# A hybrid decoder block on 8 cores: the first weight pieces joined with their columns of x, the table of constants loaded one slab earlier, and reciprocal roots by bits and Newton steps on VectorE

## The chip, the cores and the metric

The kernel runs on 8 cores of one Trainium2 chip, each with its own copy of the program and its own 128 of the 1,024 tokens (and the 128 before them, which it needs for the attention window and the convolution). The metric is the device time in microseconds of the slowest core. A profile gives one execution; its span runs from the first to the last instruction of a core.

## The reference

One layer, D = 1024, 1,024 tokens, F = 2816, everything in float32:

```
x = x + 0.5 * SwiGLU1(rms_norm(x, w1))        # SwiGLU: (silu(x Wg) * (x Wu)) Wd
h = rms_norm(x, w2);  p = h @ W_in            # conv channels B, C, v and heads q, k, v
y_c = (B * causal_conv3(C * v)) @ W_conv_out
q, k = rms_norm(q), rms_norm(k)               # per head of 64
y_a = sliding_window_attention(q, k, v, sinks) @ W_attn_out
g = sigmoid(h @ W_gate + b)
x = x + (g_c * y_c + g_a * y_a) @ W_out
x = x + 0.5 * SwiGLU2(rms_norm(x, w3))
rms_norm(x, w) = x * rsqrt(mean(x * x) + 1e-6) * w
```

Each rms_norm needs a reciprocal root. The kernel applies the factor late: it multiplies the weights with x times w, and scales the products by the factor of the row.

## The kernel before

**Work in pieces.** All weights stream from memory once, in 206 pieces of 128 x 1024 floats (512 KB), two of which make a slab (1 MB). The stream is cut by hand into stages: up1 (pieces 0 to 43, 11 chunks of 4 pieces: gate and up columns of the first SwiGLU), down1, the queries, keys and values, the conv and gate channels with attention between them, three output projections, up2 and down2. In this order every engine walks over the pieces.

**Each piece in two parts.** Matmuls run in fp32r, a shorter format, so ScalarE rounds a piece to `w_hi` (`split_hi`, L618), VectorE makes the rest `w_lo` (`split_lo`, L911), and TensorE forms hi x hi and lo x hi against `w_hi` (L329, L330), then hi x lo against `w_lo` (L333). In up1 a piece is 12 matmuls of 512 columns. The stationary side is x in two parts: `h` is made from columns of x by `h_hi` (L621) and `h_lo` (L920). The ring of `w_hi` and `w_lo` has 5 places (RING): ScalarE rounds piece p + 4 in its turn for piece p, and VectorE makes the rest of piece p + 3.

**What the first chunk hangs on.** At the start SP issues the loads in this order: `vec` (norm weights and the like), two halves of piece 0 (`tiles0`) each behind its 128 x 256 columns of x (`xt`), three times two columns of x and a piece, slabs 2 and 3, the rows of x (`x_rows`, twice 512 KB), slab 4, the table of constants `cst` (mask, identity, ones; 384 KB), slab 5 and so on. The slabs lie in 8 places (`raw`), and SP waits with slab s until the pieces of slab s - 8 have been split. The rows of x give the row factors of the first norm: ScalarE squares and sums them (`sum_squares`, L631), VectorE makes the mean (`variance`, L925), ScalarE takes the root (`square_root`, L636), VectorE makes the reciprocal with one Newton step (`rsqrt`, L933 to L937). With the factors in hand ScalarE applies Silu to chunk 0 (`silu`, L648), VectorE multiplies with the up half (`hidden`, L959), and TensorE transposes the product (`turn_hidden`, L361), so that it can be the stationary side in down1.

**The banks.** Chunk c uses banks 2(c % 2) and 2(c % 2) + 1, so chunk c + 2 may begin only when `hidden` has read chunk c: TensorE waits for `hid_made` ahead of piece 8. The transposes of chunk c - 1 stand ahead of the last piece of chunk c (`i == 3`): those of chunk 0 ahead of piece 7.

**The other three roots.** `row_factors(1, ...)` stands behind the fourth query piece and gives the factors of the second norm; `norm_keys` behind the fourth conv piece gives those of 16 query heads and 4 key groups (20 columns); `row_factors(2, ...)` stands in up2 behind its first piece. A function of ScalarE needs its table loaded: Sqrt, Silu, Exp and Sigmoid each cause a load (ACT_TABLE_LOAD) when the set in place lacks them. `settle` lets VectorE wait until its own last instruction has written.

## Time and profile before

| | us |
|---|---|
| median of 2 runs | 439.17 (438.92 to 439.42) |
| the profiled execution's own time | 439.39 |
| its span on the slowest core (core 7) | 437.5 |
| spans of the cores | 435.6 to 437.5 |
| TensorE (PE) busy | 420.6 |
| VectorE (DVE) busy | 294.7 |
| ScalarE (ACT) busy | 259.9 |
| moved by DMA | 112.48 MB, mean 257 GB/s |

The span is 1.9 us shorter than the execution's own time; the rest lies around the first and last instruction. In the timeline and in the chain of waits a row gives start, length, engine, line and the tensors, and in brackets how long the engine sat idle before and who released it. PEld is the weight load of TensorE, SPq the queue of SP that issues DMAs.

### The profile page before, as it was taken

The numbers are of one execution on the slowest core, as the hardware profiler recorded it, in microseconds if no ns is written. First come the engines' busy times: TensorE is split into PE (matmuls) and PEld (weight loads), VectorE is DVE, ScalarE is ACT, GpSimd is POOL, SyncE is SP. The second block draws the span as 40 slices with busy tenths as digits, with TensorE's granted clock in tenths as the row PEclk, the third lists the DMA queues.
The fourth block names the chain that finished last, engine by engine and source line by source line (L and its number), as shares of the span: only waits on it lengthen the run. The fifth ranks groups of instructions, "written<-read, shape, count | busy, mean of one in ns | idle before, by whom it ended". The sixth has DMA issues, their size and how long they took to land.

```text
span 437.5 us, 5748 instructions; the slowest of 8 cores (435.6 to 437.5 us)
## 1 busy us (share of the span) xinstructions
PE 420.6 (96%) x2090; PEld 348.2 (80%) x2090; DVE 294.7 (67%) x398; ACT 259.9 (59%) x374; POOL 9.4 (2%) x9
## 2 busy tenths in 40 slices
PE   3977999999999999999999999999999999999997
PEld 2766888888888888888799999987488788888885
DVE  2456555555555555555868777585599899999885
ACT  4576444444444433535976553446477998888753
POOL 0000000000000000000000101101000000000000
PEclk9996999999999999999999999999999999999999
DMA  7999997655555545454769999859799999999991
GB/s 192 312 325 337 334 322 235 192 192 187 192 174 181 208 175 195 145 207 166 246 187 303 279 288 302 274 216 302 246 291 330 341 336 329 343 336 340 321 327 77
DMA packets 17549, 112.48 MB, mean 257 GB/s; under 512 B 2032, under 2 KB 3056, under 8 KB 4592
## 3 DMA queue, kind: packets, MB, share of 16 engines
q1 hardware_dynamic: 17232, 111.06, 77.3%
q10 hardware_dynamic: 288, 1.05, 0.7%
q8 instruction: 17, 0.28, 0.3%
q14 instruction: 12, 0.10, 0.1%
HBM read 111.58 MB, written 0.52 MB: 256 GB/s over the span
## 4 chain that ended last, share of the span: by engine, by line
PE 85%; DMA 4%; DVE 3%; ACT 3%; SPq 2%; issue 2%; ACTq 0%; DVEq 0%
PE bank L329 23%; PE bank L330 23%; PE bank L333 23%; PE bank L347 12%; DMA x<-x_rows 4%; PE bank L361 4%; DVE w_lo L911 1%; PE bank L496 1%; ACT prob L631 1%; ACT h L737 0%; DVE h L920 0%; DVE x L992 0%; ACT w_hi L618 0%; SPq L272 0%; PE bank L473 0%
## 5 line engine op out<-in xcount | busy, mean ns | idle before, releaser
L911 DVE TENSOR_TENSOR w_lo<-raw,w_hi 128x1024 fp32r<-128x1024 f32 x158 | 190.7, 1234 | 52.5 <-ACT w_hi L618 51.0
L618 ACT ACTIVATE w_hi<-raw 128x1024 fp32r<-128x1024 f32 x157 | 163.8, 1059 | 95.2 <-PE bank L333 83.3
L329 PE MATMUL bank<-w_hi,h 128*128 128x512 f32 (+1 forms) x328 | 131.8, 404 | 7.5 <-ACT w_hi L667 7.1
L330 PE MATMUL bank<-w_hi,h 128*128 128x512 f32 (+1 forms) x328 | 127.6, 391 | 0.0
L333 PE MATMUL bank<-w_lo,h 128*128 128x512 f32 (+1 forms) x328 | 93.0, 390 | 0.3 <-DVE w_lo L911 0.3
L329 PEld LDWEIGHTS bank<-w_hi,h 128*128 128x128 f32 x328 | 62.8, 192 | 21.2 <-DVE h L920 7.7
L333 PEld LDWEIGHTS bank<-w_lo,h 128*128 128x128 f32 x328 | 61.6, 191 | 14.0 <-DVE w_lo L911 1.1
L330 PEld LDWEIGHTS bank<-w_hi,h 128*128 128x128 f32 x328 | 63.0, 192 | 11.1
L329 PE MATMUL bank<-w_hi,g_hi 128*128 128x512 f32 x164 | 64.8, 395 | 0.0
L330 PE MATMUL bank<-w_hi,g_lo 128*128 128x512 f32 x164 | 63.9, 389 | 0.0
L333 PE MATMUL bank<-w_lo,g_hi 128*128 128x512 f32 x164 | 47.0, 389 | 0.0
L347 PEld LDWEIGHTS bank<-h,raw 128*128 128x128 f32 x384 | 45.5, 190 | 1.2
L347 PE MATMUL bank<-h,raw 128*128 128x130 f32 x384 | 46.1, 274 | 0.0
L333 PEld LDWEIGHTS bank<-w_lo,g_hi 128*128 128x128 f32 x164 | 30.8, 188 | 6.5
L330 PEld LDWEIGHTS bank<-w_hi,g_lo 128*128 128x128 f32 x164 | 30.8, 188 | 6.4 <-issue 0.2
L329 PEld LDWEIGHTS bank<-w_hi,g_hi 128*128 128x128 f32 x164 | 30.8, 188 | 6.4 <-issue 0.2
L959 DVE SCALAR_TENSOR_TENSOR hid<-bank,rs,sil 128x256 f32<-128x256 f32 x33 | 14.9, 480 | 19.4 <-ACT sil L648 19.4
L967 DVE TENSOR_TENSOR g_lo<-bank,g_hi 128x512 fp32r<-128x512 f32 (+1 forms) x22 | 12.2, 554 | 19.8 <-ACT g_hi L655 19.8
L648 ACT ACTIVATE sil<-bank,rs 128x256 f32<-128x256 f32 x33 | 14.4, 471 | 17.9 <-PE bank L333 17.8
L911 DVE TENSOR_TENSOR w_lo<-more,w_hi 128x1024 fp32r<-128x1024 f32 x16 | 19.0, 1217 | 1.2 <-ACT w_hi L618 1.2
L618 ACT ACTIVATE w_hi<-more 128x1024 fp32r<-128x1024 f32 x16 | 16.8, 1060 | 4.6 <-DMA more<-w_slabs 2.5
L361 PE MATMUL bank<-cst,hid 128*128 128x128 f32 x74 | 12.4, 280 | 4.8 <-DVE hid L959 4.8
(108 smaller groups left out, 231.4 us busy)
## 6 DMA issues: line engine op xcount, KB each, us to landing
raw<-w_slabs SPq DMA_DIRECT2D x93, 1024.0 KB, 8.2
more<-w_slabs SPq DMA_DIRECT2D x8, 1024.0 KB, 21.4
raw<-w_pieces SPq DMA_DIRECT2D x3, 512.0 KB, 9.9
x<-x_rows SPq DMA_DIRECT2D x2, 512.0 KB, 16.9
x<-biases ACTq DMA_DIRECT2D x2, 512.0 KB, 7.0
xt<-x_t SPq DMA_DIRECT2D x3, 256.0 KB, 8.4
raw<-w_tiles SPq DMA_DIRECT2D x2, 256.0 KB, 5.2
out<-x SPq DMA_DIRECT2D x2, 256.0 KB, 4.4
```

The costliest lines, as they stand in the source:

```text
L329: pe.matmul(dst, hi, w_hi[:, slot, cols], start=first, stop=False)
L330: pe.matmul(dst, lo, w_hi[:, slot, cols], start=False, stop=False)
L333: last = pe.matmul(dst, hi, w_lo[:, slot, cols], start=False, stop=stop)
L347: last = pe.matmul(dst, stationary, moving, start=first, stop=stop)
L361: return pe.transpose(dst, src, ident)
L496: last = pe.matmul(bank[:, 4, :], val[:, b, kv * P:(kv + 1) * P], probs[:, PT0 + b * N:PT0 + (b + 1) * N], start=b == 0 and probs is g2_hi ...
L618: nc.scalar.activation(w_hi[:, ring(p), :], raw_piece(p), ACT.Copy).then_inc(hi_made, 1)
L631: nc.scalar.activation(scratch, src, ACT.Square, accum_out=ssq[:, stage, hf, b:b + 1])\
L648: nc.scalar.activation(sil[:, c % 2, b * HC:(b + 1) * HC], src, ACT.Silu, scale=rs[:, stage, own:own + 1]).then_inc(silu_done, 1)
L911: nc.vector.tensor_tensor(w_lo[:, ring(p), :], raw_piece(p), w_hi[:, ring(p), :].bitcast(F32), ALU.subtract).then_inc(lo_made, 1)
L959: nc.vector.scalar_tensor_tensor(out=hid[:, c % 2, b * HC:(b + 1) * HC], in0=src, scalar=rs[:, stage, own:own + 1], in1=sil[:, c % 2, b * ...
L967: nc.vector.tensor_tensor(lo[:, start:start + w], bank[:, 4 + c % 2, 0:w], hi[:, start:start + w].bitcast(F32), ALU.subtract).then_inc(hid ...
```

## The change

It has four parts.

1. **First pieces.** Each half of piece 0 comes with its 256 columns of x in one transfer of 128 x 768, and each of pieces 1 to 3 with its two blocks of columns in one of 128 x 1536: 5 transfers in the place of 10 and of the `xt` tensor. They lie at the starts of places 0 to 3, slabs 2 to 5 take places 4 to 7 and slabs 6 to 9 then wait for pieces 0 to 3 (split, and their columns used). `vec` is issued by ScalarE.
2. **Rows of x and table.** The rows of x stay between slabs 3 and 4 (each of the two blocks has a semaphore of its own now), and the table goes ahead of slab 4, from behind it.
3. **Roots.** `square_root` goes. VectorE makes the reciprocal root alone: a shift and a subtraction from a constant on the bits, then three Newton steps of three instructions. The first table that ScalarE loads is that of Silu.
4. **Chunk 0 later.** Its Silu moves from behind `split_hi(8)` in the turn of piece 4 to the turn of piece 5, its `hidden` from piece 4 to piece 5 (behind `split_lo(8)`), and its transposes from ahead of piece 7 to ahead of piece 9.

The queue of SP, before, from the fourth transfer of columns to slab 5 and on (ahead of these rows stand `vec`, four transfers for piece 0 and two for piece 1):

```order
L281 DMA xt<-x_t 128x2x256
L272 DMA raw<-w_pieces 128x1024
L281 DMA xt<-x_t 128x2x256
L272 DMA raw<-w_pieces 128x1024
L298 DMA raw<-w_slabs 128x2048 x2
L287 DMA x<-x_rows 128x1024 x2
L298 DMA raw<-w_slabs 128x2048
L289 DMA cst<-table 128x768
L298 DMA raw<-w_slabs 128x2048 x65
```

The same queue now, from its first transfer on:

```order
L286 DMA raw<-first 128x768 x2
L288 DMA raw<-w_pieces 128x1536 x3
L306 DMA raw<-w_slabs 128x2048 x2
L292 DMA x<-x_rows 128x1024 x2
L293 DMA cst<-table 128x768
L306 DMA raw<-w_slabs 128x2048 x66
```

Seven transfers now stand ahead of the rows of x, where 13 did, and slab 4 stands behind the table.

VectorE before, from the rests of pieces 3 to 7 over the first root (`nt`, `rs`) to the products of chunks 0 and 1 (`hid`):

```order
L911 TENSOR_TENSOR w_lo<-raw,w_hi 128x1024 x5
L925 TENSOR_SCALAR nt<-ssq 128x2
L933 RECIPROCAL nt<-nt 128x2
L934 TENSOR_TENSOR nt<-nt 128x2
L935 TENSOR_TENSOR nt<-nt 128x2
L936 TENSOR_SCALAR nt<-nt 128x2
L937 TENSOR_TENSOR rs<-nt 128x2
L959 SCALAR_TENSOR_TENSOR hid<-bank,rs,sil 128x256 x2
L911 TENSOR_TENSOR w_lo<-raw,w_hi 128x1024 x3
L967 TENSOR_TENSOR g_lo<-bank,g_hi 128x512
L959 SCALAR_TENSOR_TENSOR hid<-bank,rs,sil 128x256 x2
```

VectorE now, from the last of the three Newton steps on (the mean, two instructions on the bits and two steps like this one stand ahead):

```order
L934 SCALAR_TENSOR_TENSOR nt<-nt 128x2
L935 TENSOR_TENSOR nt<-nt 128x2
L936 SCALAR_TENSOR_TENSOR rs<-nt 128x2
L912 TENSOR_TENSOR w_lo<-raw,w_hi 128x1024
L962 SCALAR_TENSOR_TENSOR hid<-bank,rs,sil 128x256 x2
L912 TENSOR_TENSOR w_lo<-raw,w_hi 128x1024 x2
L962 SCALAR_TENSOR_TENSOR hid<-bank,rs,sil 128x256 x2
L912 TENSOR_TENSOR w_lo<-raw,w_hi 128x1024 x2
L970 TENSOR_TENSOR g_lo<-bank,g_hi 128x512
```

The rest of piece 8 (slab 4) has moved ahead of the first product of chunk 0, and the lower part of its transposes (`g_lo`) behind the product of chunk 1.

The diff, cut to its core:

```diff
-SILU_AT = {PPC * (c + 1): c for c in range(CHUNKS - 1)}
+XW = 2 * P
+SILU_AT = {PPC * (c + 1) + (c == 0): c for c in range(CHUNKS - 1)}
+TURN1_AT = {PPC * (c + 1) + (5 if c == 0 else 3): c for c in range(CHUNKS - 1)}
...
     if s < S_MORE:
-        return s % RAW, s - RAW if s >= RAW else None
+        return (s + HEAD) % RAW, s - RAW if s >= RAW + HEAD else None
...
-            sp.dma_start(vec[:, :], vectors).then_inc(vec_landed, 16)
             for k in range(2):
-                sp.dma_start(xt[:, k, :], x_t[k]).then_inc(xt_landed[k], 16)
-                sp.dma_start(raw[:, 0, k * N:(k + 1) * N], tiles0[k]).then_inc(tile_landed[k], 16)
+                sp.dma_start(raw[:, 0, k * (N + XW):(k + 1) * (N + XW)], first[k]).then_inc(tile_landed[k], 16)
             for i in range(1, 4):
-                sp.dma_start(xt[:, 2 * i:2 * i + 2, :], x_t[2 * i:2 * i + 2].rearrange("k p n -> p k n"))\
-                  .then_inc(xt_landed[i + 1], 16)
-                first_piece(i)
+                sp.dma_start(raw[:, i, 0:PIECE + 2 * XW], pieces0[i - 1]).then_inc(first_landed[i - 1], 16)
             for s in range(HEAD, SLABS):
                 if s == HEAD + 2:
                     for b in range(2):
-                        sp.dma_start(x[:, b, :], x_rows[b]).then_inc(rows_landed, 16)
-                if s == HEAD + 3:
+                        sp.dma_start(x[:, b, :], x_rows[b]).then_inc(rows_landed[b], 16)
                     sp.dma_start(cst[:, :], table).then_inc(table_landed, 16)
...
+                elif slot < 2 * HEAD:
+                    sp.wait_ge(*raw_free(slot))
+                    sp.wait_ge(h_ready, 2 * slot + 2)
...
-                    if i == 3 and c:
+                    if UP1 + c * PPC + i in TURN1_AT:
...
-                        turn_hidden(c - 1, 0, 2)
+                        turn_hidden(TURN1_AT[UP1 + c * PPC + i], 0, 2)
...
+            act.dma_start(vec[:, :], vectors).then_inc(vec_landed, 16)
             act.wait_ge(vec_landed, 16)
-            nc.scalar.activation(warm[:, :], vec[:, 0:1], ACT.Copy)
+            nc.scalar.activation(warm[:, :], vec[:, 0:1], ACT.Silu)
...
-                if p == PPC:
-                    silu(0, 0, 0, 2, PPC - 1)
                 if p == PPC - 1:
-                    act.wait_ge(rows_landed, 32)
                     for b in range(2):
+                        act.wait_ge(rows_landed[b], 16)
                         sum_squares(x[:, b, :], 0, 0, b, prob[:, :, :].rearrange("p a n -> p (a n)"))
-                    square_root(0, 2)
...
-                v, r, y, t = (nt[:, j, 0:cols] for j in range(4))
+                v, y, t = (nt[:, j, 0:cols] for j in range(3))
                 rsqrt.roots += 1
-                dve.wait_ge(root_ready, rsqrt.roots)
-                settle(nc.vector.reciprocal(y, r))
-                settle(nc.vector.tensor_tensor(t, y, y, ALU.mult))
-                settle(nc.vector.tensor_tensor(t, t, v, ALU.mult))
-                settle(nc.vector.tensor_scalar(t, t, -0.5, 1.5, ALU.mult, ALU.add))
-                nc.vector.tensor_tensor(dst, y, t, ALU.mult).then_inc(factors_ready, 1)
+                settle(nc.vector.tensor_scalar(y.bitcast(I32), v.bitcast(I32), 1, None, ALU.logical_shift_right))
+                settle(nc.vector.tensor_scalar(y.bitcast(I32), y.bitcast(I32), -1, MAGIC, ALU.mult, ALU.add))
+                for i in range(3):
+                    settle(nc.vector.scalar_tensor_tensor(out=t, in0=y, scalar=-0.5, in1=y, op0=ALU.mult, op1=ALU.mult))
+                    settle(nc.vector.tensor_tensor(t, t, v, ALU.mult))
+                    last = nc.vector.scalar_tensor_tensor(out=dst if i == 2 else y, in0=t, scalar=1.5, in1=y,
+                                                          op0=ALU.add, op1=ALU.mult)
...
```

## Rows read from the trace of the kernel before

**Rows 1.** The page: span, and busy time by engine.
```profile
span 437.5 us, 5748 instructions; the slowest of 8 cores (435.6 to 437.5 us)
...
PE 420.6 (96%) x2090; PEld 348.2 (80%) x2090; DVE 294.7 (67%) x398; ACT 259.9 (59%) x374; POOL 9.4 (2%) x9
```

**Rows 2.** Span and mean granted clock of one other core.
```profile
core 4: 436.7 us, clock 0.996
```

**Rows 3.** Chain of waits, 9 to 30 us: start us, us, what.
```profile
9.12 18.16 DMA x<-x_rows
...
28.49 1.15 ACT prob L631 x2
```

**Rows 4.** Timeline of PE, 29 to 44 us: start us, us, instruction [idle before].
```profile
29.24 1.07 PE L333 MATMUL bank<-w_lo,h 128*128 128x512 f32 x4
35.11 1.09 PE L361 MATMUL bank<-cst,hid 128*128 128x128 f32 x4 [4.80 <-DVE hid L959]
...
40.81 0.39 PE L329 MATMUL bank<-w_hi,h 128*128 128x512 f32 x1
...
43.53 0.39 PE L329 MATMUL bank<-w_hi,h 128*128 128x512 f32 x1
```

**Rows 5.** Timeline of PE on core 4: start of piece 9.
```profile
41.88 0.39 PE L329 MATMUL bank<-w_hi,h 128*128 128x512 f32 x1
```

**Rows 6.** Timeline of ACT, 32 to 34 us.
```profile
32.22 1.28 ACT L648 ACT_TABLE_LOAD   x1
33.51 0.84 ACT L648 ACTIVATE sil<-bank,rs 128x256 f32<-128x256 f32 x2
```

**Rows 7.** Timeline of SP: issue of slab 4.
```profile
9.60 0.71 SPq L298 DMA_DIRECT2D raw<-w_slabs  x1
```

**Rows 8.** DMA issues, slab 4: count, KB, us to landing.
```profile
raw<-w_slabs SPq DMA_DIRECT2D x1, 1024.0 KB, 20.3
```

**Rows 9.** Windows: length, busy by engine, PEclk, DMA share, GB/s.
```profile
5.00:20.00 15.00, 12.91 (x42) 9.58 (x43) 8.24 (x12) 8.18 (x13) 0.00 (x0) 1.00 1.01 300
20.00:30.00 10.00, 9.69 (x43) 7.62 (x41) 4.89 (x5) 6.67 (x9) 0.00 (x0) 1.00 0.99 334
30.00:33.00 3.00, 0.31 (x2) 0.00 (x0) 0.82 (x5) 2.87 (x4) 0.00 (x0) 1.00 1.03 316
33.00:36.00 3.00, 0.89 (x5) 0.92 (x6) 1.91 (x3) 2.99 (x5) 0.00 (x0) 0.61 0.98 339
```

**Rows 10.** The page's costliest groups: count | busy, mean ns | idle before.
```profile
L911 DVE TENSOR_TENSOR w_lo<-raw,w_hi 128x1024 fp32r<-128x1024 f32 x158 | 190.7, 1234 | 52.5 <-ACT w_hi L618 51.0
L618 ACT ACTIVATE w_hi<-raw 128x1024 fp32r<-128x1024 f32 x157 | 163.8, 1059 | 95.2 <-PE bank L333 83.3
...
L959 DVE SCALAR_TENSOR_TENSOR hid<-bank,rs,sil 128x256 f32<-128x256 f32 x33 | 14.9, 480 | 19.4 <-ACT sil L648 19.4
```

**Rows 11.** Timeline of DVE, the second root, 213 to 215 us.
```profile
213.52 0.17 DVE L933 RECIPROCAL nt<-nt 128x2 f32<-128x2 f32 x1 [0.27 <-ACT nt L636]
...
214.51 0.23 DVE L1039 TENSOR_SCALAR diag<-cst,rs 128x2 f32<-128x2 f32 x1
```

**Rows 12.** Timeline of PE, 216 to 217 us.
```profile
216.11 0.73 PE L333 MATMUL bank<-w_lo,h 128*128 128x512 f32 x2 [0.32 <-DVE w_lo L911]
...
216.96 0.39 PE L329 MATMUL bank<-w_hi,h 128*128 128x256 f32 x1
```

**Rows 13.** Timeline of DVE, behind the third root.
```profile
232.58 0.43 DVE L1068 TENSOR_TENSOR prob<-prob,qk_rs 128x256 f32<-128x256 f32 x1
```

**Rows 14.** Timeline of PE: the transposes of the keys.
```profile
233.84 0.38 PE L361 MATMUL bank<-cst,prob 128*128 128x128 f32 x2
```

**Rows 15.** Timeline of DVE, the fourth root, 345 to 347 us.
```profile
345.50 0.17 DVE L933 RECIPROCAL nt<-nt 128x1 f32<-128x1 f32 x1 [0.65 <-ACT nt L636]
...
346.47 4.63 DVE L911 TENSOR_TENSOR w_lo<-raw,w_hi 128x1024 fp32r<-128x1024 f32 x4
```

**Rows 16.** Timeline of PE, 347 us.
```profile
347.75 0.73 PE L333 MATMUL bank<-w_lo,h 128*128 128x512 f32 x2
```

More of the change, by code:

```diff
@@ L15 @@
 F32R = mybir.dt.float32r
+I32 = mybir.dt.int32
 ALU = mybir.AluOpType
@@ L35 @@
 EPS = 1e-6
+MAGIC = 0x5F3759DF
 NEG = -1e30
@@ L113, in raw_slot, with block_program @@
     if s < S_MORE:
-        return s % RAW, s - RAW if s >= RAW else None
+        return (s + HEAD) % RAW, s - RAW if s >= RAW + HEAD else None
     i = (s - S_MORE) % (RAW + MORE)
     return (RAW + i, s - RAW - MORE if s >= S_MORE + RAW + MORE else None) if i < MORE else (
-        (S_MORE + i - MORE) % RAW, s - RAW - MORE)
+        (S_MORE + HEAD + i - MORE) % RAW, s - RAW - MORE)
 SIGMOID_AT = {S0 + 3 * STEP + 4: 0, S0 + 3 * STEP + 5: 1, S0 + 3 * STEP + 6: 2, YC + 1: 3}
-def block_program(nc, x_rows, x_t, tiles0, pieces0, slabs, table, vectors, biases, out):
+def block_program(nc, x_rows, first, pieces0, slabs, table, vectors, biases, out):
     with ExitStack() as ctx:
@@ L146, in block_program @@
         O0, M0 = D, 2 * D
-        with nc.sbuf_tensor("xt", [P, KT, 2 * P], F32) as xt:
-            pass
         with nc.sbuf_tensor("more", [P, MORE, 2 * PIECE], F32) as more:
@@ L173, in block_program @@
         qk_rs = sb("qk_rs", [P, 20])
-        nt = sb("nt", [P, 4, 20])
+        nt = sb("nt", [P, 3, 20])
         mx = sb("mx", [P, 2, 4])
@@ L193, in block_program @@
         table_landed, vec_landed = sem("table_landed"), sem("vec_landed")
-        rows_landed, bias_landed = sem("rows_landed"), sem("bias_landed")
-        xt_landed = [sem(f"xt_landed{k}") for k in (0, 1, 2, 4, 6)]
+        rows_landed, bias_landed = [sem(f"rows_landed{b}") for b in range(2)], sem("bias_landed")
         stored = [sem(f"stored{i}") for i in range(2)]
@@ L256, in raw_piece, with in_two, x_cols @@
         def raw_piece(p):
+            if p == 0:
+                return raw[:, 0, 0:2 * (N + XW)].rearrange("p (k n) -> p k n", k=2)[:, :, 0:N]
+            if p < 2 * HEAD:
+                return raw[:, p, 0:PIECE]
             return raw_slab(p // 2)[:, p % 2 * PIECE:(p % 2 + 1) * PIECE]
+        def in_two(ap):
+            return ap.rearrange("p (k n) -> p k n", k=2)
+        def x_cols(k):
+            at = k * (N + XW) + N if k < 2 else PIECE + k % 2 * XW
+            return raw[:, k // 2, at:at + XW]
         def turned(start):
@@ L688, in _ @@
                     nc.scalar.activation(mask_r[:, :], cst[:, T_MASK:T_MASK + N], ACT.Copy).then_inc(consts_rounded, 1)
-                if c and i == 3:
-                    hidden_hi(c - 1, 0, 2)
+                if p in TURN1_AT:
+                    hidden_hi(TURN1_AT[p], 0, 2)
                 if p == PPC:
@@ L979, in _ @@
                 c, i = (p - UP1) // PPC, p % PPC
-                if p in SILU_AT and p > PPC:
+                if p in SILU_AT and p > PPC + 1:
                     hidden(0, SILU_AT[p], 0, 2)
@@ L984, in _ @@
                     row_factors(0, 2, 2)
+                if p == PPC + 1:
                     hidden(0, 0, 0, 2)
-                if c and i == 3:
-                    hidden_lo(c - 1, 0, 2)
+                if p in TURN1_AT:
+                    hidden_lo(TURN1_AT[p], 0, 2)
             def x_half(hf, b, src, factor, done):
@@ L1313 @@
         x_rows = np.ascontiguousarray(rows[c:c + 2])
-        x_t = np.ascontiguousarray(x_rows.reshape(2 * P, KT, P).transpose(1, 2, 0))
-        maps.append({"x_rows": x_rows, "x_t": x_t, "w_tiles": tiles0, "w_pieces": pieces0, "w_slabs": slabs,
+        x_t = x_rows.reshape(2 * P, KT, P).transpose(1, 2, 0)
+        first = np.ascontiguousarray(np.concatenate([tiles0, x_t[:2]], axis=2))
+        pairs = x_t[2:].reshape(3, 2, P, XW).transpose(0, 2, 1, 3).reshape(3, P, 2 * XW)
+        pieces0 = np.ascontiguousarray(np.concatenate([stream[1:2 * HEAD], pairs], axis=2))
+        maps.append({"x_rows": x_rows, "first": first, "w_pieces": pieces0, "w_slabs": slabs,
                      "table": consts, "vectors": vectors, "biases": biases})
```

45 lines of the change are left out of this document (19 added, 26 removed).

## The prediction, made before the changed kernel ran

> **What bounds the kernel now.** I read the page first: TensorE is busy 420.6 of 437.5 us [rows 1]. Little can be won from what any engine does; only the places where TensorE stands still, or runs at the lower clock, can give time back. The chain of waits shows the one large place. It goes from the rows of x, which land at 9.12 + 18.16 = 27.28 us, through the two squares, which end at 28.49 + 1.15 = 29.64 [rows 3], over the root and a table load to Silu at 33.51 [rows 6], and to the transposes of chunk 0 at 35.11. Ahead of these TensorE sat idle for 4.80 us [rows 4]. The windows add the clock: it was granted in full from 30 to 33 us and 0.61 of full on average from 33 to 36 [rows 9]. So it fell to the lower level (1.2 GHz) during the pause, but only after some 2.7 us of it; and piece 7 then ran so slowly that piece 8 began at 40.81 and piece 9 at 43.53, which is 2.72 us for a piece at full clock [rows 4]. Third come the DMAs: until 30 us they are busy all the time (share 1.01 and 0.99), at 300 GB/s from 5 to 20 us and at 334 from 20 to 30 [rows 9]. Slab 4, issued at 9.60 [rows 7], lands 20.3 us later, at 29.9 [rows 8].
>
> Core 7 is the slowest, yet core 4 is only 0.8 us shorter [rows 1, 2] and began piece 9 1.65 us earlier, at 41.88 [rows 5]. A gain at the start therefore has to be worked out for both.
>
> **The change, part by part.** All of the start's gain is decided by one question: when can TensorE begin piece 8? It waits there for both products of chunk 0, because it writes the same banks. Before, they came first and the transposes stopped piece 7; now piece 7 runs ahead of the wait, and piece 8 is what waits.
>
> The new order puts slab 4 into that wait. Both the Silu of chunk 0 (behind the rounding of piece 8 on ScalarE) and its product (behind the rest of piece 8 on VectorE) stand behind slab 4's landing, and slab 4 now stands behind the table. The steps:
>
> - Table: 384 KB, 0.393 MB at 334 GB/s, are +1.2 us on slab 4.
> - Issue: the first large transfer no longer stands behind `vec`. An issue of SP takes up to 0.71 us [rows 7]; I take 0.4 (0 to 0.7).
> - Throughput: the pieces and columns now come in rows of 3 and 6 KB, where 1, 2 and 4 KB were. The most that can be won is the gap to the rate of the slabs with their 8 KB rows: 15 us x (334 - 300) GB/s = 0.51 MB, or 1.5 us. I take 1.1, since 6 KB is near 8 (bounds 0 and 1.5).
>
> Slab 4 lands at 29.9 + 1.2 - 0.4 - 1.1 = 29.6 us (bounds 28.9 and 31.1), about where it did.
>
> Behind the landing: rounding 1.06, rest 1.23, two products of 0.48 [rows 10] and 0.15 for handing over, so 3.4 us. ScalarE's side is shorter: 1.06 and then the 1.6 us that lie between the start of Silu and the transposes (33.51 to 35.11) [rows 4, 6]. Piece 8 begins at 29.6 + 3.4 = 33.0.
>
> The factors are not late for this. The rows of x land 1.5 us earlier, at 25.8; squares until 27.0 (the first block need not wait for the second now); the mean and eleven instructions of VectorE. Five such steps took from 213.52 to 214.51, 0.20 each [rows 11], so the root takes 11 x 0.2 = 2.2 and Silu could start at 29.4. The rounding of piece 8 ends at 30.7. The two tables that ScalarE no longer loads (1.28 each [rows 6]) and the third step of Newton cost or give nothing here: slab 4 is later than both.
>
> Does TensorE pause before piece 8? The tail of piece 6 began at 29.24 [rows 4], 0.91 from its end (4 x 0.227), so piece 7 could have begun at 30.15. Weights that land 1.1 to 1.5 us earlier carry that to about 29.0 (piece by piece the columns now cost ScalarE 0.9 us behind the same landing, which eats some of it for pieces 1 to 3 but not for slabs 2 and 3). Piece 7 ends at 31.7, and the pause is 33.0 - 31.7 = 1.3 us. The clock stood 2.7 us of pause in the row above, so I let it stay up.
>
> Piece 9 begins at 33.0 + 2.7 + 0.4 for the transposes, which now lie there = 36.1. On core 7 that is 43.53 - 36.1 = 7.4 us earlier, on core 4 it is 41.88 - 36.1 = 5.8. Spans without more: 437.5 - 7.4 = 430.1 and 436.7 - 5.8 = 430.9; core 4 decides. From piece 9 on to the end of down1 TensorE has no waits in the chain, so this is carried whole. The shallower start of the ring costs nothing: slabs 6 to 9 are issued when pieces 0 to 3 are split (10 to 20 us), and the DMAs have over 10 us of work queued.
>
> **The other three roots.** There ScalarE's two steps were hidden or short, and VectorE gets six more instructions in its queue, with the rest of a weight piece behind them.
>
> - Second: before, the mean ended 0.27 ahead of 213.52, at 213.25, and the next work began at 214.51; now at 213.25 + 2.2 = 215.45, so +0.95 [rows 11]. The rest behind it is what TensorE waited for at 216.11, and the piece after it starts at 216.96 [rows 12]; only 0.39 us of that delay fits in, since the tail needs 0.46 before the next piece, which in turn waited for other columns. Cost 0.55 (0.3 to 1.0).
> - Third (20 columns): no wait for ScalarE in it, so 6 x 0.2 = +1.2. The product with the keys would begin at 232.58 + 1.2 = 233.8 and end at 234.2 [rows 13]; the transposes of the keys began at 233.84 [rows 14]. Cost 0.35 (0 to 0.7).
> - Fourth: the mean ended 0.65 ahead of 345.50, at 344.85, the four rests followed at 346.47; now 344.85 + 2.2 = 347.05, +0.6 [rows 15]. The first of them ended at 346.47 + 1.2 = 347.7, and TensorE took it at 347.75, without slack [rows 16]. Cost 0.55 (0.2 to 0.8).
>
> Together +1.45 us. If a step is dearer on VectorE, all three grow.
>
> **Sum.** 430.9 + 1.45 = 432.35 span, + 1.9 us outside it as in the profiled execution (439.39 against 437.5) = 434.25. That execution was 0.2 above the median of the runs shown, so 434.1 us: 5.1 us or 1.2% faster. A measurement of this kernel tells about 2% (8.8 us) from no change, so this is within it.
>
> **A rule against the change.** Of the DMA rate the windows say 300 GB/s while the short rows move and 334 afterwards [rows 9]. The Trainium skill (DMA: Bandwidth & Descriptors, Specifications) puts the smallest transfer for the full rate at 512 B. By that rule rows of 1 KB already run at line rate, and longer rows bring nothing; the first rival below is this case, and the trace here leans against it but can't separate the rows' length from the start's other losses.
>
> **Rivals.**
> - The larger transfers bring no rate. The 34 GB/s are then a loss of the start itself. Slab 4 lands at 29.9 + 1.2 - 0.4 = 30.7, piece 8 starts at 34.1: 435.2 us. For it: the first 5 us are as slow whatever is asked; against it: the rate rises in step with the row length.
> - The pause stays long enough for the clock. Slab 4 at 31.1 gives a pause of 2.8 us, where the clock fell before. Piece 8 then takes 5.0 instead of 2.7 us, as piece 7 did (35.11 to 40.81 less the transposes): 434.1 + 1.5 + 2.2 = 437.8.
> - The wait is hidden. If slab 4 lands at 28.3 or before, TensorE goes from piece 7 to 8 without a pause: 434.1 - 1.3 = 432.8. For it: the start's ramp may gain as well; against it: it needs all of the 1.5 us and more.
> - Slower than before: VectorE's small steps. The dependent chain on bits and Newton steps has forms that no row shows in it (integer shift, and three-operand steps on 2 columns). At s us a step the three late roots cost 33 x (s - 0.2) more. Against a gain of 5.1 us the point is s = 0.35. At the 0.48 us of the dearest nearby row (a three-operand step on 256 columns [rows 10]) it would be 434.1 + 9.2 = 443.3. Against it: 0.16 to 0.17 busy for every small step, 0.20 from start to start [rows 11].
> - The move of the transposes does nothing by itself: piece 8 needed `hid_made` anyway. That holds, and the sum has it: what the move gives is piece 7's 2.7 us ahead of the wait, not a wait less.
>
> **How the numbers follow.** My forecast 0.50; no rate 0.22; hidden 0.16; clock falls 0.08; slower 0.02; the rest elsewhere within 2%. The range is 432.0 to 437.4: below, the hidden wait with 0.8 less for the late roots; above, no rate with dearer roots or most of the clock's case. Faster by over 2% (under 430.4) would need the late roots to cost nothing and more: 0.02. Within 2% 0.96, slower by over 2% 0.02.
>
> **What would show it.** Right: slab 4 landing near 29.6; the rest of piece 8 directly behind its rounding, then the two products, and piece 8 on TensorE behind them at 33; a pause of 1 to 2 us with the clock at full; five small steps of VectorE still 0.20 apart; TensorE idle or late by half a microsecond at the second and the fourth root. Wrong: TensorE waiting in pieces 1 to 4 longer than before (columns and weights landing together), a fall of the clock at 33 us, a wait of piece 8 for the factors instead of slab 4, or rests of pieces that stay behind through up2, where VectorE has little idle time.

## The result, and the profile after

| | before | after |
|---|---|---|
| median | 439.49 us (438.92 to 440.4, 10 runs) | 435.13 us (433.74 to 436.82, 11 runs) |
| profiled execution | 439.39 us | 434.05 us |
| span of its slowest core | 437.5 (core 7) | 432.2 (core 0) |

The ratio is 0.9902 (95% interval 0.9884 to 0.9921): 4.4 us or 1.0% faster, inside the range and 1.0 us above the 434.1 forecast. The interval excludes no change, but the gain is under the 2% that the prediction named as what such a measurement tells from none. On the chips of the experiments below all executions of the kernel before and some of the others ran in a slower state (456 to 494 us, with a lower granted clock on some of the cores); these are left out, no ratio against the kernel before is given there, and the changed kernel was run again as the reference.

The page after, against [rows 1], and two cores, against [rows 2]:

```profile
span 432.2 us, 5761 instructions; the slowest of 8 cores (430.8 to 432.2 us)
...
PE 417.9 (97%) x2090; PEld 345.7 (80%) x2090; DVE 299.0 (69%) x422; ACT 253.1 (59%) x366; POOL 9.4 (2%) x9
```

```profile
core 0: 432.2 us, clock 1.000
...
core 4: 431.9 us, clock 0.999
```

TensorE is busy 2.7 us less for the same 2,090 matmuls. These are piece 7 and the transposes ahead of it, which ran at the lower clock before: together they took 5.7 us (35.11 to 40.81 [rows 4]), and at full clock a piece takes 2.72 and the four transposes 0.35 (35.27 to 35.62 below).

The chain of waits after, 0 to 37 us (start, length, what), against [rows 3]:

```profile
6.33 22.80 DMA raw<-w_slabs
29.15 1.07 ACT w_hi L626
30.30 0.71 DVE w_lo L912
31.01 0.43 issue
31.45 0.88 DVE hid L962 x2
32.37 0.50 PE bank L337
```

The chain is the one that the prediction wrote down: slab 4, its rounding, its rest, the two products of chunk 0, piece 8. TensorE around it, against [rows 4], then ScalarE and VectorE of the same core:

```profile
30.54 1.07 PE L341 MATMUL bank<-w_lo,h 128*128 128x512 f32 x4
32.37 0.50 PE L337 MATMUL bank<-w_hi,h 128*128 128x512 f32 x1 [0.76 <-DVE hid L962]
...
35.27 0.60 PE L369 MATMUL bank<-cst,hid 128*128 128x128 f32 x4
35.62 0.48 PE L337 MATMUL bank<-w_hi,h 128*128 128x512 f32 x1
```

```profile
29.15 1.06 ACT L626 ACTIVATE w_hi<-raw 128x1024 fp32r<-128x1024 f32 x1 [3.05 <-DMA raw<-w_slabs]
30.12 0.83 ACT L652 ACTIVATE sil<-bank,rs 128x256 f32<-128x256 f32 x2
```

```profile
28.31 0.16 DVE L936 SCALAR_TENSOR_TENSOR rs<-nt 128x2 f32<-128x2 f32 x1
30.30 1.23 DVE L912 TENSOR_TENSOR w_lo<-raw,w_hi 128x1024 fp32r<-128x1024 f32 x1 [1.83 <-ACT w_hi L626]
```

The pause of 4.80 us ahead of piece 7 [rows 4] is one of 0.76 ahead of piece 8; on the other cores it is 0 to 0.96. The factors were there at 28.5, 0.7 us before slab 4. Piece 9 begins at 35.62, where it began at 43.53. The windows, against [rows 9]:

```profile
0.00:5.00 5.00, 0.00 (x0) 0.00 (x0) 0.02 (x1) 2.03 (x4) 0.73 (x5) 1.00 0.67 181
5.00:20.00 15.00, 12.91 (x46) 9.78 (x47) 9.08 (x13) 8.83 (x14) 0.00 (x0) 1.00 0.98 291
20.00:30.00 10.00, 10.00 (x46) 8.29 (x45) 5.93 (x16) 5.21 (x8) 0.00 (x0) 1.00 0.99 331
30.00:33.00 3.00, 2.24 (x11) 1.53 (x10) 2.70 (x4) 1.89 (x4) 0.00 (x0) 1.00 1.03 303
33.00:36.00 3.00, 3.00 (x17) 2.47 (x16) 1.67 (x2) 2.33 (x4) 0.00 (x0) 1.00 0.95 339
```

The clock (third figure from the right) stays at full. The rate (last figure) has not risen from 5 to 20 us, where the prediction put the gain: 291 now, 300 before. It has risen in the first 5 us, to 181 GB/s on this core; the same window of the kernel before was

```profile
0.00:5.00 5.00, 0.00 (x0) 0.00 (x0) 0.00 (x0) 1.49 (x2) 0.73 (x5) 1.00 0.40 69
```

The late roots, VectorE at the second one (against [rows 11]) and TensorE around the waits behind the second, third and fourth (against [rows 12, 14, 16]):

```profile
205.36 0.17 DVE L925 TENSOR_SCALAR nt<-ssq 128x2 f32<-128x2 f32 x1
205.56 0.17 DVE L931 TENSOR_SCALAR nt<-nt 128x2 int32<-128x2 int32 x1
...
207.53 0.16 DVE L936 SCALAR_TENSOR_TENSOR rs<-nt 128x2 f32<-128x2 f32 x1
```

```profile
207.64 0.39 PE L338 MATMUL bank<-w_hi,h 128*128 128x512 f32 x1
209.33 0.73 PE L341 MATMUL bank<-w_lo,h 128*128 128x512 f32 x2 [1.30 <-DVE w_lo L912]
...
210.02 0.27 PE L338 MATMUL bank<-w_hi,h 128*128 128x256 f32 x1
...
224.88 1.95 PE L355 MATMUL bank<-h,raw 128*128 128x130 f32 x16
227.21 0.44 PE L369 MATMUL bank<-cst,prob 128*128 128x128 f32 x2 [0.38 <-DVE prob L1072]
227.48 1.96 PE L355 MATMUL bank<-h,raw 128*128 128x130 f32 x16
...
341.70 0.73 PE L341 MATMUL bank<-w_lo,h 128*128 128x512 f32 x2 [0.49 <-DVE w_lo L912]
```

The same matmuls at the second and the third root in the kernel before:

```profile
215.41 0.39 PE L330 MATMUL bank<-w_hi,h 128*128 128x512 f32 x1
...
217.18 0.28 PE L330 MATMUL bank<-w_hi,h 128*128 128x256 f32 x1
...
232.05 1.95 PE L347 MATMUL bank<-h,raw 128*128 128x130 f32 x16
...
234.06 1.96 PE L347 MATMUL bank<-h,raw 128*128 128x130 f32 x16
```

From the mean to the last step are eleven steps of 0.20 us, integer ones and three-operand ones alike (0.21 on the 20 columns of the third root). TensorE now waits 1.30, 0.38 and 0.49 us there, where it waited 0.32 at the second root [rows 12] and not at the others. These waits are not the cost, because the matmuls behind a wait can follow more closely. The cost is read between two matmuls around the wait:

- Second root: 215.41 to 217.18 before, 1.77 us; 207.64 to 210.02 now, 2.38 us. Cost 0.61, though the wait grew by 0.98.
- Third root: 232.05 to 234.06 before, 2.01 us; 224.88 to 227.48 now, 2.60 us. Cost 0.59.
- Fourth root: from the last matmul ahead of the wait to the one behind the tail, 347.40 to 348.32 before, 0.92 us; 340.82 to 342.27 now, 1.45 us. Cost 0.53.

Together 1.73 us, and on the other cores each of the three differs from this by less than 0.1.

One thing on core 0 stands in no step of the prediction. In down2 ScalarE waits for slabs, and TensorE's pieces there stretch from 1.36 to 1.5 us:

```profile
418.64 2.01 ACT L626 ACTIVATE w_hi<-more 128x1024 fp32r<-128x1024 f32 x2 [1.21 <-DMA more<-w_slabs]
```

From VectorE's product with the keys (L1072, L1068 before) to TensorE's end core 0 takes 202.3 us, where six other cores take 201.5; core 4 takes 201.9. Before, it was core 4 that was late there (202.5, against 201.7 on six cores).

The sum for core 0 then closes. The tail of piece 9 stood at 45.34 on core 7 before and stands at 37.56, 7.78 us earlier (its first matmul, 43.53 and 35.62, now overlaps the transposes): 437.5 - 7.78 + 1.73 + 0.8 = 432.25.

### The profile page after: what moved, and what is told of

It is laid out like the page before. It is cut to its first block, busy times and chain, and to the rows that moved or that the text cites. A ratio compares the mean times of both kernels' runs of the same rounds, so it can differ in the third digit from the quotient of the medians.

```text
span 432.2 us, 5761 instructions; the slowest of 8 cores (430.8 to 432.2 us)
## 1 busy us (share of the span) xinstructions
PE 417.9 (97%) x2090; PEld 345.7 (80%) x2090; DVE 299.0 (69%) x422; ACT 253.1 (59%) x366; POOL 9.4 (2%) x9
## 4 chain that ended last, share of the span: by engine, by line
PE 63%; DMA 17%; DVE 12%; issue 3%; ACT 3%; SPq 1%; DVEq 0%; ACTq 0%
PE bank L341 16%; PE bank L337 16%; PE bank L338 16%; DMA more<-w_slabs 12%; PE bank L355 10%; DVE w_lo L912 7%; DMA raw<-w_slabs 5%; PE bank L369 3%; ACT w_hi L626 1%; DVE h L920 1%; DVE hid L962 1%; PE bank L504 1%; DVE x L996 0%; PE bank L481 0%; PE bank L480 0%
## 5 line engine op out<-in xcount | busy, mean ns | idle before, releaser
L341 PE MATMUL bank<-w_lo,h 128*128 128x512 f32 (+1 forms) x328 | 91.9, 386 | 1.8 <-DVE w_lo L912 1.8
L337 PEld LDWEIGHTS bank<-w_hi,h 128*128 128x128 f32 x328 | 62.1, 189 | 20.8 <-DVE h L920 8.2
L338 PEld LDWEIGHTS bank<-w_hi,h 128*128 128x128 f32 x328 | 62.3, 190 | 11.0
L796 ACT ACTIVATE cv<-cv,vec 128x128 f32<-128x128 f32 x8 | 3.2, 403 | 23.2 <-DVE cv L1094 23.2
```

The costliest lines, as they stand in the source:

```text
L337: pe.matmul(dst, hi, w_hi[:, slot, cols], start=first, stop=False)
L338: pe.matmul(dst, lo, w_hi[:, slot, cols], start=False, stop=False)
L341: last = pe.matmul(dst, hi, w_lo[:, slot, cols], start=False, stop=stop)
```

## The experiments

Each kernel is the changed one with the edit shown. Theory: the gain lies in the start, in three parts (earlier data, piece 7 ahead of the wait, the clock kept), and the late roots give 1.5 to 2 us of it back. The kernels ran on three chips, four on each (one chip: the changed kernel again, the order as before, the loads alone, both; another: the table, roots 2 to 4, all roots, Silu first; the third: two steps, the two ways of cutting the first transfers, half of the last slabs). The start and the late roots are therefore compared by the spans of the cores that kept the clock (medians), which are 430.7 for the changed kernel on one chip and 431.0 on another (the half slabs below, same path up to down2).

**The changed kernel again** (no edit).

> The changed kernel once more, so that the others of this call can be read against it on the same chip. Median 434 to 436 us; spans of the cores 430.8 to 432.2 us as before where the clock stays at full, and in some of the executions one or more cores at a mean clock of 0.995 and some 2 us longer, because TensorE's pause ahead of piece 8 (0 to 1 us in the profile) lies near the point at which the clock falls.

Median 435.64 us (433.42 to 436.41). Seven cores at full clock took 430.3 to 431.3, core 1 took 433.3 at 0.995. Its TensorE, and the windows of it (columns as above):

```profile
32.71 0.65 PE L337 MATMUL bank<-w_hi,h 128*128 128x512 f32 x1 [2.07 <-DVE hid L962]
33.15 0.63 PE L338 MATMUL bank<-w_hi,h 128*128 128x512 f32 x1
```

```profile
30.00:33.00 3.00, 0.93 (x4) 0.48 (x3) 2.36 (x4) 2.68 (x5) 0.00 (x0) 0.98 1.00 347
33.00:36.00 3.00, 3.00 (x8) 2.32 (x8) 2.98 (x5) 2.96 (x5) 0.00 (x0) 0.50 1.01 363
```

Slab 4 landed at 29.49 on this core and at 28.1 to 28.8 on the other seven. The pause grew to 2.07 us, the granted clock went to 0.50 (the 1.2 GHz level) and the matmuls of piece 8 start 0.43 us apart instead of 0.23. This is the rival of the falling clock, on one core. Among the twelve executions of the changed kernel beside the kernel before, eight have one to three cores at 0.995 or 0.996, and take 434.5 to 436.8 us; the four without take 433.7, 434.1, 434.2 and 435.1. (One of the twelve, 435.5, is not among the 11 of the table.)

**Order of chunk 0 as before**, loads and roots as changed.

```diff
-SILU_AT = {PPC * (c + 1) + (c == 0): c for c in range(CHUNKS - 1)}
-TURN1_AT = {PPC * (c + 1) + (5 if c == 0 else 3): c for c in range(CHUNKS - 1)}
+SILU_AT = {PPC * (c + 1): c for c in range(CHUNKS - 1)}
+TURN1_AT = {PPC * (c + 1) + 3: c for c in range(CHUNKS - 1)}
...
                 split_hi(p + AHEAD)
+                if p == PPC:
+                    silu(0, 0, 0, 2, PPC - 1)
```

(and `hidden` of chunk 0 behind the root, ahead of the rest of piece 8)

> The changed kernel with the order of chunk 0 as it was: Silu of chunk 0 behind the rounding of piece 8, its product behind the root and ahead of the rest of piece 8, its transposes ahead of piece 7. Loads and roots stay as changed. Theory: the transposes need Silu behind the rounding of slab 4 (ends 30.2), two Silus and a product, so they start at about 31.7, while piece 6 ends at about 29.2: a pause of 2.5 us ahead of piece 7, with 2.7 us of piece 7 still to do behind it, so piece 9 begins about 1.7 us later than with the change (35.9), and more where the clock falls, which I expect on several cores (0.991 to 0.996). Median 436 to 439. Rival: the order gives nothing, piece 8 needs the product in any case; then 434 to 436 as the changed kernel.

Median 436.56 (436.01 to 436.83), on the same chip as the changed kernel's 435.64. Core 2:

```profile
31.42 0.63 PE L369 MATMUL bank<-cst,hid 128*128 128x128 f32 x4 [2.68 <-DVE hid L964]
```

The pause is back ahead of piece 7, 1.86 to 2.97 us on the eight cores. Four cores lost the clock and took 434.1 to 434.9; the four others 432.0 to 432.7. Against the 430.3 to 431.3 of the changed kernel that is 1.6 us for running piece 7 ahead of the wait, as expected, and the shorter pause keeps the clock on most cores. The rival falls.

**The loads alone**, roots and order as before. The recorded text says that the table went ahead of slab 4; in the kernel that ran it stood behind, as in the kernel before, so slab 4 lands about a microsecond earlier in it than the text assumes.

```diff
                     for b in range(2):
                         sp.dma_start(x[:, b, :], x_rows[b]).then_inc(rows_landed[b], 16)
+                if s == HEAD + 3:
                     sp.dma_start(cst[:, :], table).then_inc(table_landed, 16)
```

(with the edit above, and `square_root` on ScalarE for all four roots as in the kernel before)

> Only the loads as changed (first pieces with their columns in one transfer each, the table ahead of slab 4, the norm weights issued by ScalarE); roots and the order of chunk 0 as in the kernel before. Theory: the squares end at 26.1 instead of 29.6, the root and two table loads follow, and Silu now waits for the rounding of slab 4 (30.2), so it starts at about 30.2 plus a table load of 1.3 = 31.5 instead of 33.5, the transposes at 33.1 instead of 35.1. The pause ahead of piece 7 is about 4 us, the clock falls on every core (0.991 to 0.996). Late roots as before (1.5 us less than with the change). Median 436 to 438: loads alone give 2 to 3 of the 4.4 us. Rival: the loads give all of the gain, 433 to 435.

One execution, 436.06 us; its cores took 431.4 to 434.2, with seven of eight clocks at 0.991 to 0.996. ScalarE on core 0, then TensorE on core 1:

```profile
27.77 1.06 ACT L627 ACTIVATE w_hi<-raw 128x1024 fp32r<-128x1024 f32 x1 [0.72 <-DMA raw<-w_slabs]
28.84 1.28 ACT L657 ACT_TABLE_LOAD   x1
30.14 0.84 ACT L657 ACTIVATE sil<-bank,rs 128x256 f32<-128x256 f32 x2
```

```profile
31.86 1.09 PE L370 MATMUL bank<-cst,hid 128*128 128x128 f32 x4 [3.76 <-DVE hid L971]
```

Silu starts at 30.14 and not 31.5, since slab 4 came at 27.77. The pause is 2.8 to 3.8 us where it was 4.0 to 4.8. The loads alone are worth some 3.4 us (439.49 to 436.06, one execution and on two chips), more than the 2 to 3 expected. What the rest of the change adds depends on the core: the median core takes 432.9 here and 430.8 in the changed kernel on the same chip, 2.1 us less, but the slowest core, which makes the time, takes 434.2 here and 433.3, 434.3, 434.5 and 431.6 there. In the times the rest is therefore under 1 us net (436.06 against 435.64): the order gives, the late roots and the table's place take.

**The table behind slab 4**, nothing else. (The same edit alone.)

> The changed kernel with the table of constants behind slab 4 again. Theory: slab 4 lands 1.2 us earlier (28.0 instead of 29.1), the rest of piece 8 and the products of chunk 0 with it, TensorE has no pause or at most 0.3 us before piece 8, span 0.5 to 0.9 us shorter, fewer runs with a fall of the clock. Rival (landing isn't FIFO, or the table is what the transposes then wait for): slab 4 lands at 29 all the same, or a wait at piece 9.

432.4, 434.05 and 434.26 us; in the profile, the first of them, cores 429.7 to 430.6, and no wait of piece 8 for the products. In the other two executions one and two cores have a mean clock of 0.996 and take 432.3 to 432.5, so clock falls have not gone. Slab 4's rounding starts at 27.16 (median of the cores) against 28.41 in the changed kernel run again, 1.25 us, and against 28.05 and 28.09 in the two kernels of the same chip with the table ahead (the next one, and all four roots on ScalarE), 0.9 us. The prediction had +1.2. Only 0.8 us reach the spans (429.9 against 430.7, medians), because the pause there was only 0 to 1.0 us where the clock was kept.

**Roots 2 to 4 on ScalarE again**, the first stays on VectorE.

```diff
+            def square_root(e, cols):
+                act.wait_ge(var_ready, e + 1)
+                nc.scalar.activation(nt[:, 1, 0:cols], nt[:, 0, 0:cols], ACT.Sqrt).then_inc(root_ready, 1)
```

> The changed kernel with the second, third and fourth root as before (Sqrt on ScalarE, reciprocal and one Newton step on VectorE); the first root stays on VectorE. Theory (the late roots cost 1.6 us because VectorE gets six more steps of 0.2 us each ahead of rests that TensorE takes without slack): TensorE's wait at the second root falls from 1.30 to 0.3 us, the waits at the third and fourth go, span 1.5 us shorter, 1.2 to 1.8. Rival (that time is lost to something else, such as the earlier stream): same time, waits stay.

Median 433.6 us. Seven cores 428.5 to 429.2, against 430.3 to 431.3: 1.9 us by the medians. (Core 3 had slab 4 at 30.92 and a pause of 3.05; it took 431.4.) TensorE at the second root:

```profile
207.77 0.73 PE L341 MATMUL bank<-w_lo,h 128*128 128x512 f32 x2 [0.36 <-DVE w_lo L920]
```

The 1.30 are 0.36 again, and all three stretches around the waits are as long as before the change (1.80 us at the second root on core 0, where it was 1.77). The three late roots on VectorE cost 1.73 us on TensorE and 1.9 by the spans of two chips, not 1.45.

**Two Newton steps instead of three.** The factors are then less exact.

```diff
-                for i in range(3):
+                for i in range(2):
```

> The changed kernel with two Newton steps in place of three, in all four roots (a factor with about 5e-6 relative error). Three small dependent steps of 0.21 us go from each root: 0.62 us. Theory: at the first root nothing changes (the factors are ready before slab 4 lands); at the second and the fourth TensorE's wait for the rest of a piece shortens by up to 0.62 (1.30 and 0.49 us waits become 0.7 and 0), at the third its 0.38 goes. Sum: 1.3 to 1.5 us shorter, spans of undisturbed cores 429.3 to 429.9 against 430.3 to 431.2; median 433 to 434.5. This gives about the same as ScalarE's roots (1.5 to 2). Rival: the late roots cost nothing by their length and ScalarE's roots gave 2 us for another reason; then no change in the spans.

Median 432.76 (431.47 to 434.57). Seven cores 428.5 to 429.3, 1.7 us less than with three; core 7 had slab 4 at 30.01, a pause of 2.18, a clock of 0.996 and 432.0 us. The sum expected was 1.3 to 1.5. Nine late steps of 0.20 are 1.8 us: nearly every one is on the path. TensorE's 1.30 at the second root became

```profile
207.99 0.73 PE L341 MATMUL bank<-w_lo,h 128*128 128x512 f32 x2 [0.71 <-DVE w_lo L912]
```

So it is the length of VectorE's chain, and nothing else about ScalarE's roots.

**All four roots on ScalarE**, order and loads as changed.

> The changed kernel with all four roots as before, so that two table loads stand around the first. Theory: at the late roots 1.5 us shorter as in the kernel with only these; at the start the second load (Silu) falls between the rounding of piece 8 and Silu, 1.28 us behind slab 4's landing: piece 8 begins at about 33.1 instead of 32.4 and the pause grows to 1.5 us or more, where some cores lose the clock. Span 0 to 1 us shorter than the changed kernel's in a core without a fall, the median about the same, 434 to 436. Rival (the first root on VectorE gives nothing): median as low as with the late roots alone changed.

The theory's 434 to 436 is missed, and the rival's low median came: 431.48, 432.4 and 432.51 us, cores 428.9 to 429.7, pauses 0.54 to 0.86 (core 7: 1.54), no clock lost. Core 7:

```profile
28.56 1.06 ACT L626 ACTIVATE w_hi<-raw 128x1024 fp32r<-128x1024 f32 x1 [0.68 <-DMA raw<-w_slabs]
29.64 1.28 ACT L656 ACT_TABLE_LOAD   x1
30.93 0.84 ACT L656 ACTIVATE sil<-bank,rs 128x256 f32<-128x256 f32 x2
```

The load of Silu's table lies behind the rounding, and there VectorE is busy with the rest of piece 8 for 1.23 us; the load of Sqrt's lies in the wait for slab 4. Two loads of 1.28 on ScalarE cost 0.5 us of span (429.3 against 428.8, medians). So with the new order the first root on VectorE is worth 0.5 us a core. The times don't show it (433.6 with only the late roots on ScalarE): two of those four executions had a core with a lower clock and one had slab 4 at 30.92, while here slab 4 came by 28.56 on all cores of the profile and no execution had a lower clock.

**Silu and product of chunk 0 ahead of slab 4's turn**, transposes still ahead of piece 9.

```diff
-SILU_AT = {PPC * (c + 1) + (c == 0): c for c in range(CHUNKS - 1)}
+SILU_AT = {PPC * (c + 1): c for c in range(CHUNKS - 1)}
...
-                if p == PPC + 1:
```

> The changed kernel with chunk 0's Silu ahead of the rounding of piece 8 and its product ahead of the rest of piece 8; the transposes stay ahead of piece 9. Theory (piece 8 waits for the products of chunk 0, and these only for slab 4 because of the order): Silu starts as the factors are there, at 28.6 us, ahead of slab 4's landing; the pause of TensorE before piece 8 (0.4 to 1.0 us in six of eight cores) goes, the clock falls on no core in any run, span 0.8 us shorter in the profile, and the median 1 to 2 us lower, since the runs between 434.5 and 436.8 lose their clock falls. Rival (piece 8 needs slab 4 rounded anyway, so the wait stays): same pause, now for w_hi of piece 8.

Median 432.27 (431.95 to 432.53), the closest set of all; cores 429.5 to 430.7, every clock at 0.999 or 1.000 in the profile. Tail of piece 7, then of piece 8:

```profile
30.46 1.07 PE L341 MATMUL bank<-w_lo,h 128*128 128x512 f32 x4
33.18 1.07 PE L341 MATMUL bank<-w_lo,h 128*128 128x512 f32 x4
```

They are 2.72 us apart: no pause, and so on seven cores. Core 6 shows the rival: slab 4 came at 29.91 there, and piece 8 waited for its rounding,

```profile
31.11 0.47 PE L337 MATMUL bank<-w_hi,h 128*128 128x512 f32 x1 [0.46 <-ACT w_hi L626]
```

The factors were ready before slab 4 in the changed kernel, and Silu stood behind slab 4 for nothing. That order costs 0.6 us directly (430.1 against 430.7, medians) and some 3 in the median of the times, on two chips and where 1 to 2 were expected: piece 8 could begin 3.2 us behind slab 4's landing, and now 1.2 us behind it (29.91 to 31.11), so a late slab has 2 us of room.

**Both**: this order, and roots 2 to 4 on ScalarE.

> The changed kernel with Silu of chunk 0 ahead of the rounding of piece 8 and its product ahead of the rest of piece 8 (transposes stay ahead of piece 9), and roots 2 to 4 by ScalarE's Sqrt as in the kernel before; the first root stays on VectorE. The two edits lie in different places, so their gains should add: 432.3 (order alone) less 1.5 to 2 for the roots = 430.5 us, spans 428 to 429, no pause ahead of piece 8 and full clock on all cores. Rival: the gains are the same gain (both only keep the clock up), then 432.3.

Median 431.11 (430.58 to 431.59), against 435.64 for the changed kernel on the same chip: 4.5 us or 1.0% faster. Cores 428.1 to 428.6 and 429.8, no wait of piece 8 on any core. By the spans the gains add (430.1 to 428.35, medians, 1.75 us for the roots); by the medians of the times the roots give 1.2 of the 1.5 to 2 expected. It is the fastest kernel of the study.

**Columns apart**: the joining undone. Each of the first five transfers is two again, at the same places.

```diff
-                sp.dma_start(raw[:, i, 0:PIECE + 2 * XW], pieces0[i - 1]).then_inc(first_landed[i - 1], 16)
+                for cut in (slice(PIECE, PIECE + 2 * XW), slice(0, PIECE)):
+                    sp.dma_start(raw[:, i, cut], pieces0[i - 1][:, cut]).then_inc(first_landed[i - 1], 16)
```

> The changed kernel with only the joining undone: each of the first five transfers is two again, first the columns of x, then the weights, at the same places and with the same bytes (10 issues; rows of 1 and 2 KB, 2 and 4 KB in the place of 3 and 6 KB). Theory: the start is bound by the queue of SP, which needs 0.4 to 0.85 us to issue one transfer and can't hand over small ones as fast as the DMAs move them; so slab 2 is issued about 2.5 us later than with the change (3.07), the DMAs move some 110 to 130 GB/s in the first 5 us instead of 181, and slab 4, the squares and piece 9 come 0.7 to 1.2 us later. Median 435.5 to 437. Rival, the step of the prediction: the length of the rows sets the rate from 5 to 20 us; then the window from 5 to 20 us shows it (291 GB/s falls by 10 or more). Rival: neither, 434 to 436 with slab 4 at 29.1 as before.

433.81, 433.93 and 434.51 us, cores 430.5 to 432.0. The windows of core 0:

```profile
0.00:5.00 5.00, 0.00 (x0) 0.00 (x0) 0.00 (x0) 1.49 (x2) 0.73 (x5) 1.00 0.60 123
5.00:20.00 15.00, 13.40 (x45) 10.35 (x46) 9.46 (x13) 9.64 (x15) 0.00 (x0) 1.00 0.98 312
```

The theory and the first rival miss; the second rival, neither, is nearest. The first 5 us do move less (123 GB/s), since SP issues slab 2 at 6.17 and not at 3.07; but the next 15 us move more (312), and slab 4 is rounded from 28.71 on (median), where two kernels with the joined loads on this chip have 28.71 (the half slabs below) and 28.38 (two steps). Counted to 20 us, core 0 has moved 5 x 123 + 15 x 312 = 5.3 MB here and 5 x 181 + 15 x 291 = 5.3 MB in the changed kernel, where core 7 had 5 x 69 + 15 x 300 = 4.8 MB before. Rows of 1 to 4 KB are as fast as rows of 3 and 6 KB. Joining the transfers gives at most 0.3 us at slab 4 and in the spans (431.3 against 431.0).

**By partitions**: the same ten issues, as two halves of 64 partitions each.

```diff
+                for cut in (slice(0, P // 2), slice(P // 2, P)):
+                    sp.dma_start(raw[cut, i, 0:PIECE + 2 * XW], pieces0[i - 1][cut, :]).then_inc(first_landed[i - 1], 16)
```

> The changed kernel with each of the first five transfers as two halves of 64 partitions: 10 issues again, but the rows keep their 3 and 6 KB. If the number of issues sets the start (theory), slab 4 lands as late as with the columns apart, within 0.3 us, and the first 5 us move as little. If the length of the rows sets it, slab 4 lands as with the change (29.1) and the first 5 us move about 180 GB/s. An issue of half the descriptors may also take less of SP's time; then it lies between the two. Median 434 to 437.

Median 436.6 (436.24 to 436.89), cores 432.4 to 435.0. Core 0:

```profile
0.00:5.00 5.00, 0.00 (x0) 0.00 (x0) 0.00 (x0) 1.49 (x2) 0.73 (x5) 1.00 0.59 101
5.00:20.00 15.00, 11.10 (x38) 8.14 (x39) 7.76 (x12) 7.69 (x14) 0.00 (x0) 1.00 1.01 273
```

Slab 4 is 2.0 us later than with the columns apart (30.75 against 28.71), with the same number of issues and longer rows. All three expectations miss. So neither the number nor the row length decides; what differs is that each transfer spans 64 partitions and not 128.

**Half of the last slabs.** Of the last 20 slabs only the first half is loaded; the products there work on what the place held.

```diff
+                cut = slice(0, PIECE if s >= SLABS - 20 else 2 * PIECE)
```

> The changed kernel, but of the last 20 slabs only the first half (one of two pieces) is loaded, the second half of the computation there works on what the place held before. It asks whether the last 60 us wait for memory. Theory: core 0 (201.2 us from the product with the keys to the end) and core 4 lose their 0.8 and 0.4 us over the other cores (200.4), since ScalarE's roundings no longer wait for slabs; the other cores stay; median 0 to 0.8 us under the changed kernel, 434 to 435.5. Rival: the memory delays every core by more than the waits show, then all cores are 1 us shorter or more. Second rival: no effect, the 0.8 us come from something else.

Median 433.27 (433.19 to 434.65). ScalarE has no wait for a slab left in the last 38 us, and all eight cores take 201.5 or 201.6 us from the product with the keys to the end. But so do the cores of the changed kernel run again (201.5, one core 201.7) and those with the columns apart on this chip (201.5 or 201.6), with all slabs loaded. The delay of core 0 was not there to be removed, so this run doesn't test it. That it was memory rests on ScalarE's waits for slabs in the profile where it occurred. What the run does show is that the other cores lose nothing to memory at the end.

## Why the prediction was right, and where it was not

**The chain at the start: right.** Behind slab 4 come rounding, rest and two products: forecast 3.4 us, measured 3.22 (29.15 to 32.37). Piece 8 was put at 33.0 and piece 9 at 36.1; they came at 32.37 and 35.62. The factors were not late, and piece 7 did move ahead of the wait, as the experiment with the old order shows (1.6 us and the clock).

**Slab 4 at 29.6: near in size, wrong in a cause.** It came at 29.15 here, and between 28.05 and 28.71 (medians of the cores) in the other profiles with these loads. The table's +1.2 measured 0.9 to 1.25. The two terms for earlier data, 0.4 for the issue and 1.1 for throughput, were too small together: with the table behind it slab 4 landed at 27.1 where it had landed at 29.9 (medians), and in the profile above the two terms must have been 29.9 + 1.2 - 29.1 = 2.0 us. The throughput term was put on longer rows from 5 to 20 us. There the rate did not rise, and with the columns apart at most 0.3 us is lost: this is the step that failed. By the Trainium skill (DMA: Bandwidth & Descriptors, Specifications) 512 B are enough for the full rate, and the runs agree in that rows of 1 to 4 KB moved 312 GB/s where rows of 3 and 6 KB moved 291. The prediction weighed that rule and leaned the wrong way. Its rival on that rule, though, would have had slab 4 at 30.7; that it names 435.2 us, next to the measured 435.13, is chance.

**Where the earlier data come from: only bounded.** With the loads as changed, joined or not, the rows of x are squared by 25.4 to 26.0, against 29.0 before (medians of the cores): 3.0 to 3.6 us earlier, where the prediction had 2.6 (29.64 to 27.0 on core 7). Its two terms are both there. The second block of rows landed at 26.65 and now lands at 24.6, 2.0 us earlier for 1.5; and the squares end 1.4 us behind it instead of 2.4, since the first block need not wait for the second. Of the differences left for the landing, `vec` no longer heads SP's queue (0.44 us: the next issue began at 1.18, now the first at 0.74), the columns of two blocks come as one row of 2 KB instead of two of 1 KB, and they lie elsewhere. They weren't run one by one, and what each gives stays open. So does whether rows of 1 KB were slower than those of 2 KB.

**The pause: right in kind, but the clock's rival was under-priced.** Forecast 1.3 us with the clock kept; the profile has 0 to 0.96, since the wait ended 0.6 us sooner. The prediction gave the falling clock 0.08 as a case of a late slab on all cores. But the time is that of the slowest of eight, and one core with slab 4 a microsecond later is enough. In the profiles of this study pauses up to 1.9 us never cost the clock, those from 2.0 to 3.1 did on some cores and not on others, all longer ones did. "The clock stood 2.7 us" held only for the one row that it was read from. This fits the median, 1 us above the forecast, and the four executions without it, 434.3 on average.

**The late roots: right in mechanism, one term too small.** Forecast 0.55 + 0.35 + 0.55 = 1.45, measured 0.61 + 0.59 + 0.53 = 1.73, and 1.9 in the spans by putting ScalarE back. At the second root the delay of 0.95 came (TensorE's wait grew by 0.98), and the "0.39 us of that delay" did fit in behind it: 0.37. The mis-sized term is the third root. There the product with the keys stood 3.03 us behind the mean (229.55 to 232.58) and stands 4.34 behind it (222.38 to 226.72), 1.31 us more instead of 1.2, as steps on 20 columns take 0.21; the transposes began 0.07 us behind the product's end, which the sum had at nothing, and the matmuls behind them 0.05 later than they used to. The price of a step held, and the rival of dearer steps fell.

**Which core decides: wrong.** Core 4 was to decide; core 0 did in the profile, by 0.8 us of waits for slabs in down2, a term that the sum hadn't got. Core 4 itself took 431.9 and not 432.35. So the slowest core's 432.2, next to the forecast of 432.35, is in part luck: the start was 0.4 us better on core 7's path (7.78 for 7.4), the late roots 0.3 dearer, and the 0.8 stood in no sum.

**What to carry to other kernels.** When a wait for data can't be removed, place the work that is independent of it ahead and keep the rest out of its queue: Silu needed nothing of slab 4, and standing behind it took 2 us from the room that each of eight cores has for a late landing. Price a chain of small dependent steps by its length, and subtract only what the rows behind the wait can make up. Read a cost between two fixed instructions and not from the wait alone: at the second root the wait said 0.98 and the cost was 0.61. Before a gain is booked for larger transfers, look whether the queue was ever empty.

## What the runs showed of the hardware

- Transfers of 64 partitions are slow: ten of them in the place of five with 128 put slab 4 back by 2.0 us or more. The Trainium skill (DMA: Bandwidth & Descriptors, Rules for kernel authors) advises one transfer of 128 partitions over two to disjoint halves. That advice holds here, and the cost was not that of the extra issues, since ten issues cut by columns cost at most 0.3 us.
- SP's issues were 3.1 us later with the columns apart (slab 2 at 6.17 against 3.07), and slab 4 was not: from 5 to 20 us the DMAs were busy all the same (share 0.98).
- A table load took 1.28 us and the function after it began 0.01 us later (28.84 + 1.28, 30.14). The Trainium skill (ScalarE: Activation LUTs, What ACT_TABLE_LOAD costs) adds about 1.4 us for a drain to it; no row here has one, and the measurement decides.
- `vec`, issued by ScalarE at 0.74 us, landed 3.5 us later, with SP's large transfers beside it; from SP's queue, alone in front, it had taken 1.9. ScalarE's first work waited 1.81 us for it.
